# An encoder layer on eight cores: eight adaLN blocks and the weight casts move behind other stages, and three DVE operations per tile move to ACT

## The chip, the cores and the metric

The kernel runs on the eight NeuronCores of one Trainium2 chip. Each core computes one batch element alone; there is no traffic between cores. The time is the device time of the slowest core, in microseconds (us). A core has TensorE (PE, matmuls into the eight banks of PSUM), VectorE (DVE), ScalarE (ACT), GpSimd (POOL) and SyncE (SP). Here POOL and SP only issue DMA transfers: POOL those that change the type from float32 to bfloat16 and the stores of results, SP the plain ones. Each engine works through its own queue in order and waits on semaphores for the others.

## The reference

Per batch element, with S = 4096 tokens and width 1024:

```
mod = silu(c) @ w_ada + b_ada                      # 6 x 1024: sh1, sc1, g1, sh2, sc2, g2
h   = rms_norm(x) * (1 + sc1) + sh1
q, k, v, qk_m, v_m, o_m, gates = split(h @ w_in)
y_attn = attention(rope(rms_norm(q)), rope(rms_norm(k)), v)    # 8 heads, 2 KV heads, head size 64
y_mem  = bidirectional_mlstm(qk_m, v_m, o_m, gates)            # 4 heads, head size 128
x = x + g1 * (concat(y_attn, y_mem) @ w_out)
h = rms_norm(x) * (1 + sc2) + sh2
x = x + g2 * ((silu(h @ w_gate) * (h @ w_up)) @ w_down)
out = rms_norm(x)
```

`mod` is a vector of 6144 numbers. Its first 2048 (sh1 and sc1) are needed for the first `h`; the other 4096 not before the output projection.

## The kernel before

The program is written out by hand. A helper `op` (and `dma` for transfers) emits one instruction and, from lists of buffers read and written, the semaphore waits ahead of it; line 122 is where all DMAs are recorded. Two consequences matter here. A DMA that writes a buffer waits for the DMA that wrote it before: all small constants share the buffer `cB`, the eight stores to `hT_s` share `hTsB`, the weight casts share `wsB`, so each of these groups goes one transfer at a time. And several readers of one PSUM bank take turns in program order. `cx.barrier()` makes every engine wait for everything that was emitted before it.

The stages, in order:

- **Start.** `w_ada` comes in 12 blocks of 512 columns. `ada_block(n)` (L256 to L269) computes one: eight matmuls with a single output row (L260), a DVE copy of that row (L263), four tiny matmuls that turn it into four columns (L266), and a DVE add of the bias into `modT` (L268). The next block's matmuls read the same buffer `modB` that the add writes. Blocks 0 to 3 run here, alone.
- **Normalization** (L310 to L342). For each of 32 tiles of 128 tokens: load x, sum of squares on ACT (L288), Ln and Exp for the root (L290, L291), scaling on DVE (L292), eight transposes on PE (L297), and eviction with scale and shift into `hT`, on ACT (L301) for every fourth tile and on DVE (L305) for the others. Blocks 4 to 7 stand among tiles 12 to 15, blocks 8 to 11 among tiles 26 to 29. Behind the loop `hT` is stored to `hT_s` in eight transfers of 1 MB, then comes a barrier.
- **Attention projection** (L589 to L685). POOL loads the weights `watt`, SP loads the tables cos, sin, the gains and the gate bias. For each of 32 tiles: PE multiplies `hT` by `watt` (L627, L632). ACT copies q and k to `qkf` (L635, L636). DVE copies v to `Vaug` (L637), adds the gate bias (L639), squares `qkf` (L641) and sums per head (L642); ACT makes the root (L644, L645); DVE applies gains and rotation (L646 to L654), scales to `qn` (L656) and doubles k into `kd` (L660). `stage_b` transposes `qn` and `kd` on PE two tiles later, and ACT copies the result to `QT` (L672) and `KT` (L674). Most buffers exist three times.
- **Attention** (L690 to L847). POOL first issues eight casts of `w_gate` and `w_up` to bfloat16 in memory. Then 32 sets (4 head pairs x 8 query blocks) of 32 key tiles each: scores on PE (L801), Exp on ACT (L818), output on PE (L828). At a set's end DVE makes two reciprocals (L733), PE spreads them (L745), DVE multiplies into `yst` (L758), and POOL stores the two halves to `mix_s`. A barrier ends the stage.
- **mLSTM**, which reads `hT_s` again, and **output projection and FFN**, which reads `mix_s`, the cast weights and the rest of `modT`.

Of the kernel before, what the change touches and what calls it, by code (L numbers as in the profile page):

```python
# [8 lines left out]
F32 = mybir.dt.float32  # L9
BF16 = mybir.dt.bfloat16  # L10
# [7 lines left out]
NB = 8  # L18
# [115 lines left out]
def build():  # L134
# [40 lines left out]
    with ExitStack() as es:  # L175
# [5 lines left out]
        def sb(stack, name, shape, dt):  # L181
            return stack.enter_context(nc.sbuf_tensor("s_" + name, list(shape), dt))
# [26 lines left out]
        epsT = sb(es, "epsT", [128, 1], F32)  # L209
        cB = Buf()  # L210
# [15 lines left out]
        with ExitStack() as pm:  # L226
# [10 lines left out]
            cTt = sb(p0, "cTt", [128, 8], F32)  # L237
            cond = sb(p0, "cond", [128, 8], BF16)
            gmixT = sb(p0, "gmixT", [128, 8], F32)
            gffnT = sb(p0, "gffnT", [128, 8], F32)  # L240
            tmp8 = sb(p0, "tmp8", [128, 8], F32)
            badaT = sb(p0, "badaT", [128, 48], F32)
            mrow = [sb(p0, "mrow%d" % i, [1, 512], F32) for i in range(2)]
# [12 lines left out]
            def ada_block(n):  # L256
                i = n % NWA
                bk = nbank()
                for k in range(8):
                    op(PE, lambda k=k: nc.tensor.matmul(ps[bk][0:1, :], cond[:, k:k + 1], wa[i][:, k, :], start=(k == 0), stop=(k == 7)),  # L260
                       r=[modB, waB[i]], w=[psB[bk]])
# [16 lines left out]
            for n in range(4, 8):  # L278
                dma(QP, wa[n % NWA][:], wada_d[n], w=[waB[n % NWA]])
# [30 lines left out]
            with ExitStack() as p1:  # L310
# [10 lines left out]
                for tt in range(NT):  # L321
# [7 lines left out]
                    if 12 <= tt < 16:  # L329
                        ada_block(tt - 8)  # L330
                    if tt == 15:
                        for n in range(8, 12):
                            dma(QP, wa[n % NWA][:], wada_d[n], w=[waB[n % NWA]])
                    if 26 <= tt < 30:
                        ada_block(tt - 18)
                pend_b()
                for tb in range(NB):
                    dma(QS, hT_s[tb], hT[:, :, tb * 512:(tb + 1) * 512], r=hTB[tb * 4:tb * 4 + 4], w=[hTsB])
                if DEBUG:
                    dma(QS, dbg["hT"], hT[:], r=hTB)  # L340
                phase0b()
                cx.barrier()  # L342
            p0.close()
            if STOP_AFTER <= 1:
                return nc, dbg
# [242 lines left out]
            with ExitStack() as pa:  # L588
                with ExitStack() as p2:  # L589
# [31 lines left out]
                    for tt in range(NT):  # L621
# [15 lines left out]
                        op(DVE, lambda: nc.vector.tensor_copy(Vaug[:, tt, :, 0:64], ps[bkv][:, 128:256].rearrange("p (g d) -> p g d", g=2)),  # L637
# [3 lines left out]
                        op(DVE, lambda: nc.vector.tensor_tensor(out=sqb[:], in0=qkf[i][:], in1=qkf[i][:], op=ALU.mult), r=[qkfB[i]], w=[wkB])  # L641
# [5 lines left out]
                        for a in range(2):  # L647
# [12 lines left out]
                        op(DVE, lambda: nc.vector.tensor_copy(kd[i][:].rearrange("p (g u d) -> p g u d", g=2, u=2),  # L660
                                                              qn[i][:, 512:640].rearrange("p (g d) -> p g d", g=2).unsqueeze(2).broadcast_to([128, 2, 2, 64])),
# [28 lines left out]
                for q4 in range(4):  # L690
                    rs = slice(q4 * 704, (q4 + 1) * 704)
                    dma(QP, wg_s[rs, :], wg_d[rs, :], w=[wsB])
                    dma(QP, wu_s[rs, :], wu_d[rs, :], w=[wsB])
                with ExitStack() as p3:
                    NPT = 3
# [90 lines left out]
                    for it in range(N + LA):  # L786
                        if INTERLEAVE and not mdone and it % 2 == 0:
                            try:
                                next(mgen)
                            except StopIteration:  # L790
                                mdone = True
# [54 lines left out]
                    cx.banks = list(range(8))  # L846
                    cx.barrier()  # L847
# [183 lines left out]
```

How the kernel before makes its waits and increments, by code:

```python
    def wait_tok(self, tok):  # L49
        if tok is None:
            return
        sem, val = tok
        if sem is self.sem and not self.selfsync:
            return
        if self.waited.get(id(sem), 0) >= val:
            return
        self.e.wait_ge(sem.h, val)
        self.waited[id(sem)] = val
# [45 lines left out]
    def op(self, E, fn, r=(), w=()):  # L104
        ex = [b for b in r if b.excl]
        if ex:
            r = [b for b in r if not b.excl]
            w = list(w) + ex
        self._deps(E, r, w)
        inst = fn()
        E.sem.val += 1
        inst.then_inc(E.sem.h, 1)
        self._mark((E.sem, E.sem.val), r, w)
# [1 line left out]
    def dma(self, Q, out, in_, r=(), w=()):  # L115
        s = Q.sems[Q.i % len(Q.sems)]
        Q.i += 1
        E = Q.eng
        if s.val > 0:
            E.wait_tok((s, s.val))
        self._deps(E, r, w)
        inst = E.e.dma_start(out=out, in_=in_)
        s.val += 16
        inst.then_inc(s.h, 16)
        self._mark((s, s.val), r, w)
```

## Time and profile before

| | us |
|---|---|
| median of 3 runs (3946.0 to 4133.11) | 3950.32 |
| the profiled execution | 3949.9 |
| its span on the slowest core (of 3927.6 to 3948.3) | 3948.3 |
| busy in the span: PE, ACT, DVE, POOL | 2906.1, 1704.8, 1323.9, 91.7 |

Busy time is the time in which an engine has an instruction under way. These sums mix stages with different limits, so the argument goes by stages. In the timeline of the slowest core the start reaches to 75 us, the normalization and its stores to 258 us, the attention projection to 569 us, attention to 1961 us, the mLSTM to 2683 us, and the output projection and FFN to the end.

### The profile page before, as it was taken

How to read it: one execution, taken by the hardware profiler on the slowest of the kernel's cores; microseconds unless marked ns; L12 is line 12 of the kernel's file. 1: busy time of each engine (PE TensorE's matmuls, PEld its weight loads, DVE VectorE, ACT ScalarE, POOL GpSimd, SP SyncE). 2: the span in 40 equal slices, each digit the busy share in tenths (PEclk: the TensorE clock that was granted, in tenths of full speed). 3: DMA queues.
4: the chain of work that ended last, by engine and by line, in shares of the span. 5: the costliest groups of instructions: out<-in, count | busy, mean ns of one | idle time of the engine just before them, and what ended most of it. 6: DMA issues, size and time to landing. Idle time of an engine off the chain costs nothing.

```text
span 3948.3 us, 47138 instructions; the slowest of 8 cores (3927.6 to 3948.3 us)
## 1 busy us (share of the span) xinstructions
PE 2906.1 (74%) x13702; PEld 1160.0 (29%) x13702; DVE 1323.9 (34%) x2086; ACT 1704.8 (43%) x2774; POOL 91.7 (2%) x164
## 2 busy tenths in 40 slices
PE   2336557878878887887687567444988988989888
PEld 1222221212211211221144334222433434434334
DVE  1537751121121112112115554673233233233232
ACT  1512226767767776776624344342122122221221
POOL 0000000000000000000000000000000000000000
PEclk9757777888888887888788778666988989989889
DMA  7640016000000000000142212005432333333422
GB/s 132 149 137 1 1 22 98 3 3 5 3 3 5 3 3 4 4 3 3 20 114 86 43 70 74 18 6 134 138 122 92 123 113 106 118 104 108 130 91 81
DMA packets 115047, 244.42 MB, mean 62 GB/s; under 512 B 29040, under 2 KB 46832, under 8 KB 108656
## 3 DMA queue, kind: packets, MB, share of 16 engines
q1 hardware_dynamic: 83312, 178.36, 14.0%
q0 software_dynamic: 31488, 63.06, 8.5%
q8 instruction: 120, 1.97, 0.2%
q14 instruction: 127, 1.04, 0.1%
HBM read 245.70 MB, written 45.09 MB: 74 GB/s over the span
## 4 chain that ended last, share of the span: by engine, by line
PE 64%; DVE 16%; issue 7%; DMA 6%; ACT 5%; DVEq 0%; ACTq 0%; POOLq 0%; POOL 0%; SPq 0%
PE psall L828 15%; PE psall L801 8%; PE psall L946 8%; PE psall L950 8%; PE psall L963 8%; PE psall L442 4%; PE psall L745 3%; DVE s_rrow L733 3%; PE psall L927 3%; PE psall L482 2%; PE psall L454 1%; ACT s_h2T L301 1%; DMA wg_s<-w_gate 1%; PE psall L549 1%; DMA hT_s<-s_hT 1%
## 5 line engine op out<-in xcount | busy, mean ns | idle before, releaser
L818 ACT ACTIVATE s_PT<-psall 128x1024 bf16<-128x1024 f32 x1024 | 951.5, 1139 | 184.3 <-PE psall L801 183.2
L828 PE MATMUL psall<-s_PT,s_Vaug 128*65 128x512 bf16 x2048 | 668.2, 410 | 247.3 <-ACT s_PT L818 245.7
L733 DVE RECIPROCAL s_rrow<-psall 1x512 f32<-1x512 f32 x64 | 210.1, 3320 | 917.5 <-PE psall L828 917.5
L801 PE MATMUL psall<-s_QT,s_KT 64*128 64x512 bf16 x2048 | 417.5, 411 | 10.0 <-DVE s_yst L758 10.0
L946 PE MATMUL psall<-s_h2T,s_wgt 128*128 128x512 bf16 x1408 | 345.0, 389 | 53.9 <-ACT s_h2T L301 53.9
L950 PE MATMUL psall<-s_h2T,s_wut 128*128 128x512 bf16 x1408 | 337.0, 383 | 0.0
L828 PEld LDWEIGHTS psall<-s_PT,s_Vaug 128*65 128x65 bf16 x2048 | 150.3, 113 | 579.7 <-issue 579.7
L953 ACT ACTIVATE s_sg<-psall 128x512 f32<-128x512 f32 x176 | 105.1, 597 | 473.9 <-PE psall L946 470.6
L963 PE MATMUL psall<-s_wdT,s_act 128*128 128x512 bf16 x1408 | 305.2, 379 | 0.0
L954 DVE TENSOR_TENSOR s_act<-s_sg,psall 128x512 bf16<-128x512 f32 x176 | 121.0, 688 | 519.1 <-PE psall L950 499.7
L801 PEld LDWEIGHTS psall<-s_QT,s_KT 64*128 64x128 bf16 x2048 | 96.7, 94 | 451.9 <-issue 451.8
L946 PEld LDWEIGHTS psall<-s_h2T,s_wgt 128*128 128x128 bf16 x1408 | 139.7, 100 | 227.7 <-issue 69.1
L442 PE MATMUL psall<-s_hblk,s_wm 128*128 128x512 bf16 x768 | 185.7, 393 | 8.0 <-DMA s_wm<-w_in 8.0
L950 PEld LDWEIGHTS psall<-s_h2T,s_wut 128*128 128x128 bf16 x1408 | 139.2, 99 | 171.1 <-issue 8.7
L963 PEld LDWEIGHTS psall<-s_wdT,s_act 128*128 128x128 bf16 x1408 | 137.9, 98 | 166.0
L297 PE MATMUL psall<-s_ident,s_xn 128*128 128x128 bf16 x512 | 58.3, 284 | 172.4 <-DVE s_xn L292 166.0
L970 ACT ACTIVATE s_junk<-s_x2t 128x1024 bf16<-128x1024 f32 x32 | 33.8, 1056 | 276.2 <-DVE s_x2t L968 276.2
L627 PE MATMUL psall<-s_watt,s_hT 128*128 128x512 bf16 x256 | 106.0, 589 | 45.8 <-DMA s_watt<-w_in 45.8
L577 PE MATMUL psall<-s_ident,s_hn 128*128 128x128 bf16 x128 | 14.9, 308 | 156.2 <-DVE s_hn L571 156.2
L734 ACT COPY s_Osb<-psall 64x512 f32<-64x512 f32 x64 | 37.1, 579 | 214.8 <-DVE s_rrow L733 214.8
L745 PE MATMUL psall<-s_rrow,s_ones_f 1*64 1x512 f32 x128 | 116.8, 1062 | 5.6 <-DVE s_rrow L733 5.6
L758 DVE TENSOR_TENSOR s_yst<-s_Osb,psall 64x512 bf16<-64x512 f32 x64 | 43.5, 679 | 218.3 <-PE psall L745 197.1
(153 smaller groups left out, 2814.7 us busy)
## 6 DMA issues: line engine op xcount, KB each, us to landing
s_wgt<-wg_s SPq DMA_DIRECT2D x176, 256.0 KB, 2.9
s_wut<-wu_s SPq DMA_DIRECT2D x176, 256.0 KB, 2.8
s_xt<-x SPq DMA_DIRECT2D x64, 512.0 KB, 4.6
s_hblk<-hT_s SPq DMA_DIRECT2D x32, 1024.0 KB, 4.8
out<-s_ot POOLq DMA_DIRECT2D x32, 512.0 KB, 2.9
s_wa<-w_ada POOLq DMA_DIRECT2D x12, 1024.0 KB, 13.0
hT_s<-s_hT SPq DMA_DIRECT2D x8, 1024.0 KB, 4.8
s_mb<-mix_s SPq DMA_DIRECT2D x8, 1024.0 KB, 6.7
```

Source lines behind the costliest of these rows:

```text
L442: op(PE, lambda k=k: nc.tensor.matmul(ps[bk][:, :], wm[:, k, wi, :], hb_[:, k, :], start=(k == 0), stop=(k == 7)), r=[wmB, hbB], w=[psB[bk]])
L627: op(PE, lambda k=k, bq=bq: nc.tensor.matmul(ps[bq][:, :], hT[:, k, tsl], watt[:, k, 0:512], start=(k == 0), stop=(k == 7)), r=[hTB[tt], w ...
L733: op(DVE, lambda e=e, ob=ob: nc.vector.reciprocal(rrow[i][e][64:65, :], ps[ob][64:65, :]), r=[OB[i][e]], w=[rrB[i][e]])
L745: op(PE, lambda e=e: nc.tensor.matmul(ps[2 * sl + e][0:64, :], ones_f[64:65, 0:64], rrow[i][e][64:65, :], start=True, stop=True), r=[rrB[i ...
L801: op(PE, lambda e=e, hp=hp: nc.tensor.matmul(ps[2 * sl + e][:, :], KT[hp:hp + 64, g, kt * 128:(kt + 1) * 128], QT[hp:hp + 64, pr, qb * 512 ...
L818: op(ACT, lambda: nc.scalar.activation(out=PT[pi][:], in_=psall[:, sl * 1024:(sl + 1) * 1024], func=AF.Exp, scale=0.125), r=[pairB[sl]], w ...
L828: op(PE, lambda e=e, ob=ob: nc.tensor.matmul(ps[ob][0:65, :], Vaug[:, kt, g, :], PT[pi][:, e * 512:(e + 1) * 512], start=(kt == 0), stop=( ...
L927: op(PE, lambda k=k, bk=bk, hf_=hf_, ti=ti: nc.tensor.matmul(ps[bk][:, :], mb[:, k, ti * 128:(ti + 1) * 128], wo[:, k, hf_ * 512:(hf_ + 1) ...
L946: op(PE, lambda k=k, bg_=bg_, wi=wi: nc.tensor.matmul(ps[bg_][:, :], wgt[wi][:, k * 128:(k + 1) * 128], h2T[:, k, :], start=(k == 0), stop ...
L950: op(PE, lambda k=k, bu_=bu_, wi=wi: nc.tensor.matmul(ps[bu_][:, :], wut[wi][:, k * 128:(k + 1) * 128], h2T[:, k, :], start=(k == 0), stop ...
L954: op(DVE, lambda bu_=bu_, si=si, j=j: nc.vector.tensor_tensor(out=act[:, j, :], in0=sg[si][:], in1=ps[bu_][:, :], op=ALU.mult), r=[sgB[si] ...
L963: op(PE, lambda j=j, bk=bk, hs=hs, ti=ti: nc.tensor.matmul(ps[bk][:, :], act[:, j, ti * 128:(ti + 1) * 128], wdT[:, j, hs], start=(j == 0) ...
```

## The change

It does five things. The blocks 4 to 11 leave the normalization. Their weights get eight buffers of their own (`wa2`) and are loaded by POOL during attention, one every 24 steps of its loop from step 8 on; the blocks themselves come behind a barrier after attention, followed by `phase0b` (the scale for the second norm) and another barrier. The `hT_s` stores move behind the barrier that ends the normalization, so that this barrier no longer waits for them. The eight weight casts move to the steps 248, 272, 296 and 320 of the attention loop, two each. In the attention projection the copy of v, the square and the doubling of k move from DVE to ACT.

```diff
-            def ada_block(n):
-                i = n % NWA
+            def ada_block(n, wbuf=None, wbufB=None):
+                if wbuf is None:
+                    wbuf, wbufB = wa[n % NWA], waB[n % NWA]
                 bk = nbank()
...
             for n in range(4):
                 ada_block(n)
             mk_scale(scale1, 8, gmixT)
-            for n in range(4, 8):
-                dma(QP, wa[n % NWA][:], wada_d[n], w=[waB[n % NWA]])
...
                     pend_b = pb
-                    if 12 <= tt < 16:
-                        ada_block(tt - 8)
-                    if tt == 15:
-                        for n in range(8, 12):
-                            dma(QP, wa[n % NWA][:], wada_d[n], w=[waB[n % NWA]])
-                    if 26 <= tt < 30:
-                        ada_block(tt - 18)
                 pend_b()
-                for tb in range(NB):
-                    dma(QS, hT_s[tb], hT[:, :, tb * 512:(tb + 1) * 512], r=hTB[tb * 4:tb * 4 + 4], w=[hTsB])
...
-                phase0b()
                 cx.barrier()
             p0.close()
+            for tb in range(NB):
+                dma(QS, hT_s[tb], hT[:, :, tb * 512:(tb + 1) * 512], r=hTB[tb * 4:tb * 4 + 4], w=[hTsB])
...
-                        op(DVE, lambda: nc.vector.tensor_copy(Vaug[:, tt, :, 0:64], ps[bkv][:, 128:256].rearrange("p (g d) -> p g d", g=2)),
+                        op(ACT, lambda: nc.scalar.copy(out=Vaug[:, tt, :, 0:64], in_=ps[bkv][:, 128:256].rearrange("p (g d) -> p g d", g=2)),
                            r=[psB[bkv]], w=[VB])
...
-                        op(DVE, lambda: nc.vector.tensor_tensor(out=sqb[:], in0=qkf[i][:], in1=qkf[i][:], op=ALU.mult), r=[qkfB[i]], w=[wkB])
+                        op(ACT, lambda: nc.scalar.activation(out=sqb[:], in_=qkf[i][:], func=AF.Square), r=[qkfB[i]], w=[wkB])
...
-                        op(DVE, lambda: nc.vector.tensor_copy(kd[i][:].rearrange("p (g u d) -> p g u d", g=2, u=2),
-                                                              qn[i][:, 512:640].rearrange("p (g d) -> p g d", g=2).unsqueeze(2).broadcast_to([128, 2, 2, 64])),
+                        op(ACT, lambda: nc.scalar.copy(out=kd[i][:].rearrange("p (g u d) -> p g u d", g=2, u=2),
+                                                       in_=qn[i][:, 512:640].rearrange("p (g d) -> p g d", g=2).unsqueeze(2).broadcast_to([128, 2, 2, 64])),
                            r=[qnB[i]], w=[kdB[i]])
...
-                for q4 in range(4):
-                    rs = slice(q4 * 704, (q4 + 1) * 704)
-                    dma(QP, wg_s[rs, :], wg_d[rs, :], w=[wsB])
-                    dma(QP, wu_s[rs, :], wu_d[rs, :], w=[wsB])
...
                     for it in range(N + LA):
+                        if it % 24 == 8 and it // 24 < 8:
+                            n_ = 4 + it // 24
+                            dma(QP, wa2[n_ - 4][:], wada_d[n_], w=[wa2B[n_ - 4]])
+                        if it % 24 == 8 and 10 <= it // 24 < 14:
+                            q4 = it // 24 - 10
+                            rs = slice(q4 * 704, (q4 + 1) * 704)
+                            dma(QP, wg_s[rs, :], wg_d[rs, :], w=[wsB])
+                            dma(QP, wu_s[rs, :], wu_d[rs, :], w=[wsB])
...
                     cx.banks = list(range(8))
                     cx.barrier()
+                    for n in range(4, 12):
+                        ada_block(n, wa2[n - 4], wa2B[n - 4])
+                    phase0b()
+                    cx.barrier()
```

How the order of instructions moves, at the three places that the prediction speaks of. A row has the line, the operation, output and inputs, the shape, and in brackets the engines or DMA semaphores that it waits for.

ACT in the attention projection, one tile and the beginning of the next, before (`s_qkf` are the copies of q and k, `s_ss` the root):

```order
L635 COPY s_qkf1<-psall 128x512 [waits pe]
L636 COPY s_qkf1<-psall 128x128 [waits act,pe]
L644 ACTIVATE s_ss101<-s_ss101,s_epsT 128x10 [waits dve]
L645 ACTIVATE s_ss101<-s_ss101 128x10 [waits act]
L672 COPY s_QT<-psall 128x4x128 [waits pe]
L674 COPY s_KT<-psall 128x2x128 [waits act]
L635 COPY s_qkf2<-psall 128x512 [waits pe]
```

The same place with the change:

```order
L626 COPY s_qkf1<-psall 128x512 [waits pe]
L627 COPY s_qkf1<-psall 128x128 [waits act,pe]
L628 CAST s_Vaug<-psall 128x2x64 [waits act]
L632 ACTIVATE s_sqb1<-s_qkf1 128x640
L635 ACTIVATE s_ss101<-s_ss101,s_epsT 128x10 [waits dve]
L636 ACTIVATE s_ss101<-s_ss101 128x10 [waits act]
L651 COPY s_kd1<-s_qn1 128x256 [waits dve]
L663 COPY s_QT<-psall 128x4x128 [waits pe]
L665 COPY s_KT<-psall 128x2x128 [waits act]
L626 COPY s_qkf2<-psall 128x512 [waits pe]
```

Three instructions are new on ACT. The copy to `kd` waits for DVE (it reads `qn`) and stands ahead of `QT`, `KT` and the next tile's copies.

POOL's queue from the attention weights on, before (`s_watt`; `wg_s` and `wu_s` are the casts, `s_yst` a set's output):

```order
L122 DMA s_watt<-w_in 128x8x16
L122 DMA wg_s<-w_gate 64x11264
L122 DMA wu_s<-w_up 64x11264
...
L122 DMA mix_s<-s_yst00 64x512
L122 DMA mix_s<-s_yst01 64x512
```

With the change, from the same DMA on, and further on, around the first casts (`s_wa20` is the first of the eight new buffers):

```order
L122 DMA s_watt<-w_in 128x8x16
L122 DMA s_wa20<-w_ada 128x4096
L122 DMA s_wa21<-w_ada 128x4096
L122 DMA mix_s<-s_yst00 64x512
L122 DMA mix_s<-s_yst01 64x512
L122 DMA s_wa22<-w_ada 128x4096
...
L122 DMA wg_s<-w_gate 64x11264
L122 DMA wu_s<-w_up 64x11264
L122 DMA mix_s<-s_yst00 64x512
L122 DMA mix_s<-s_yst01 64x512
```

Ahead of the first set's stores there were eight casts; now there are two loads of `w_ada`. The casts follow after the seventh set's stores: two, then four in a row after the eighth set's, then two.

PE from attention to the mLSTM, with the change (`s_rrow` is a set's reciprocal, `s_LP` the mLSTM's first operand):

```order
L734 MATMUL psall<-s_rrow01,s_ones_f 64x512
L261 MATMUL psall<-s_wa20,s_cond 1x512 x8
L267 MATMUL psall<-s_ones_f,s_mrow0 128x1 x4
L261 MATMUL psall<-s_wa21,s_cond 1x512 x8
L267 MATMUL psall<-s_ones_f,s_mrow1 128x1 x4
...
L359 MATMUL psall<-s_LP,s_triu_f 128x128
```

Before, `s_LP` followed the last `s_rrow` directly; now the eight blocks with the two barriers stand between them.

## Rows read from the trace of the kernel before

**Rows 1.** Windows of the attention projection: length, then busy time by engine, clock, DMA.

```profile
281.00:569.00 288.00, 162.90 (x704) 80.57 (x704) 216.36 (x416) 67.94 (x192) 0.00 (x0) 0.71 0.00 1
```

**Rows 2.** Timeline of the normalization: start, length, instruction, [idle before <-releaser].

```profile
78.10 4.30 ACT L301 ACTIVATE s_hT<-psall,s_modT,s_scale 128x128 bf16<-128x128 bf16 x8
...
112.11 4.30 ACT L301 ACTIVATE s_hT<-psall,s_modT,s_scale 128x128 bf16<-128x128 bf16 x8
...
222.77 4.31 ACT L301 ACTIVATE s_hT<-psall,s_modT,s_scale 128x128 bf16<-128x128 bf16 x8 [5.34 <-DVE s_xn L292]
...
234.11 6.92 DVE L305 TENSOR_SCALAR s_hT<-psall,s_scale,s_modT 128x128 bf16<-128x128 bf16 x16
```

**Rows 3.** Timeline of SP's DMA queue, issues alone.

```profile
215.97 37.73 SPq L122 DMA_DIRECT2D hT_s<-s_hT  x8
258.80 0.33 SPq L122 DMA_DIRECT2D s_cos_t<-ropecos  x1
263.20 0.33 SPq L122 DMA_DIRECT2D s_sin_t<-ropesin  x1
273.89 0.33 SPq L122 DMA_DIRECT2D s_g<-g  x1
278.29 0.33 SPq L122 DMA_DIRECT2D s_gateb<-gateb  x1
```

**Rows 4.** Timeline, end of the weight load and first DVE reduction.

```profile
277.96 0.88 POOL L122 DMA_DIRECT2D s_watt<-w_in  x1 [15.98 <-DMA s_watt<-w_in]
...
287.69 0.82 DVE L642 TENSOR_REDUCE s_ss<-s_sqb 128x10 f32<-128x640 f32 x1
```

**Rows 5.** Timeline of one token tile in the attention projection.

```profile
383.80 0.82 DVE L642 TENSOR_REDUCE s_ss<-s_sqb 128x10 f32<-128x640 f32 x1
...
384.72 0.30 ACT L644 ACTIVATE s_ss<-s_ss,s_epsT 128x10 f32<-128x10 f32 x1 [6.30 <-DVE s_ss L642]
...
385.23 0.57 ACT L672 COPY s_QT<-psall 128x512 bf16<-128x512 bf16 x1
...
385.43 0.82 DVE L646 TENSOR_TENSOR s_qg<-s_qkf,s_g 128x640 f32<-128x640 f32 x1 [0.80 <-ACT s_ss L645]
...
386.15 0.59 ACT L635 COPY s_qkf<-psall 128x512 f32<-128x512 f32 x1
...
386.88 0.27 ACT L636 COPY s_qkf<-psall 128x128 f32<-128x128 f32 x1
...
390.00 0.82 DVE L656 TENSOR_TENSOR s_qn<-s_ro,s_ss 128x640 bf16<-128x640 f32 x1 [0.17 <-DVE s_ro L654]
...
390.99 0.23 DVE L660 COPY s_kd<-s_qn 128x256 bf16<-128x256 bf16 x1 [0.17 <-DVE s_qn L656]
...
392.54 0.82 DVE L642 TENSOR_REDUCE s_ss<-s_sqb 128x10 f32<-128x640 f32 x1
```

**Rows 6.** Timeline of DVE, first sets of attention.

```profile
654.26 6.57 DVE L733 RECIPROCAL s_rrow<-psall 1x512 f32<-1x512 f32 x2 [28.23 <-PE psall L828]
676.93 0.68 DVE L758 TENSOR_TENSOR s_yst<-s_Osb,psall 64x512 bf16<-64x512 f32 x1 [16.10 <-DMA mix_s<-s_yst]
...
707.89 6.57 DVE L733 RECIPROCAL s_rrow<-psall 1x512 f32<-1x512 f32 x2 [27.74 <-PE psall L828]
...
750.42 6.57 DVE L733 RECIPROCAL s_rrow<-psall 1x512 f32<-1x512 f32 x2 [28.02 <-PE psall L828]
```

**Rows 7.** Groups by line: names, shapes, count, busy us, mean ns, idle before.

```profile
L288 ACT ACTIVATE s_junk<-s_xt 128x1024 bf16<-128x1024 f32 x32 | 33.7, 1054 | 80.5 <-DVE s_xn L292 65.2 <-DMA s_xt<-x 15.3
...
L290 ACT ACT_TABLE_LOAD x1 | 1.3, 1283 | 0.1
```

**Rows 8.** Timeline of three adaLN blocks' matmuls, two alone, one among tiles.

```profile
54.64 3.57 PE L260 MATMUL psall<-s_wa,s_cond 128*1 128x512 bf16 x8 [0.52 <-DVE s_modT L268]
...
61.49 3.57 PE L260 MATMUL psall<-s_wa,s_cond 128*1 128x512 bf16 x8 [0.52 <-DVE s_modT L268]
...
140.52 1.89 PE L260 MATMUL psall<-s_wa,s_cond 128*1 128x512 bf16 x8
```

More of the change, by code:

```diff
@@ L209, in build @@
         epsT = sb(es, "epsT", [128, 1], F32)
+        cTt = sb(es, "cTt", [128, 8], F32)
+        cond = sb(es, "cond", [128, 8], BF16)
+        gmixT = sb(es, "gmixT", [128, 8], F32)
+        gffnT = sb(es, "gffnT", [128, 8], F32)
+        tmp8 = sb(es, "tmp8", [128, 8], F32)
+        badaT = sb(es, "badaT", [128, 48], F32)
+        mrow = [sb(es, "mrow%d" % i, [1, 512], F32) for i in range(2)]
         cB = Buf()
@@ L236, in build @@
             p0 = ExitStack()
[L237 to L243, printed above, removed]
             mrB = [Buf(), Buf()]
@@ L254, in build @@
                 dma(QP, wa[n][:], wada_d[n], w=[waB[n]])
-            def ada_block(n):
-                i = n % NWA
+            def ada_block(n, wbuf=None, wbufB=None):
+                if wbuf is None:
+                    wbuf, wbufB = wa[n % NWA], waB[n % NWA]
                 bk = nbank()
                 for k in range(8):
-                    op(PE, lambda k=k: nc.tensor.matmul(ps[bk][0:1, :], cond[:, k:k + 1], wa[i][:, k, :], start=(k == 0), stop=(k == 7)),
-                       r=[modB, waB[i]], w=[psB[bk]])
+                    op(PE, lambda k=k: nc.tensor.matmul(ps[bk][0:1, :], cond[:, k:k + 1], wbuf[:, k, :], start=(k == 0), stop=(k == 7)),
+                       r=[modB, wbufB], w=[psB[bk]])
                 m = n % 2
@@ L688, in build @@
                     return nc, dbg
-                for q4 in range(4):
-                    rs = slice(q4 * 704, (q4 + 1) * 704)
-                    dma(QP, wg_s[rs, :], wg_d[rs, :], w=[wsB])
-                    dma(QP, wu_s[rs, :], wu_d[rs, :], w=[wsB])
                 with ExitStack() as p3:
+                    wa2 = [sb(p3, "wa2%d" % i, [128, 8, 512], BF16) for i in range(8)]
+                    wa2B = [Buf() for _ in range(8)]
                     NPT = 3
```

## The prediction

> **What bounds the kernel now.** I read the chain of waits first, then the timeline of the stretches that the change touches, then the SP queue. The stages follow each other behind barriers and each has its own limit.
>
> The normalization stage (75 to 241 us) repeats every four token tiles. ACT evicts every fourth tile; these evictions start at 78.10 us and, two of them later, at 112.11: 17.0 us for four tiles, as long as no adaLN block stands between them [rows 2]. With the eight blocks its last ACT-evicted tile starts at 222.77 and its last DVE eviction ends at 241.03.
>
> Behind it SP is the limit. The eight hT_s stores stand in its queue behind all 32 x loads; they start at 215.97, each waits for the one before, and the next load (cos) goes out at 258.80 after a barrier [rows 3]. Then cos, sin, gains and gate bias also go one by one, since each writes the same bookkeeping buffer cB. The first DVE reduction of the attention projection comes at 287.69 [rows 4].
>
> The attention projection runs to 569 us. DVE is busy 216 of its 288 us, PE 163, ACT only 68 [rows 1]. One tile takes 8.74 us, from reduction to reduction (383.80 to 392.54) [rows 5]. DVE goes from one instruction to the next all the time, except for 0.8 us while ACT makes the root (Ln, Exp). ACT's evictions lie beside DVE's work.
>
> In attention one set of 32 key tiles takes 42.5 us (reciprocals at 707.89 and 750.42); the second set took 53.6 us (654.26 to 707.89) because DVE waited 16.10 us for a mix_s store that stood in POOL's queue behind the eight weight casts [rows 6].
>
> **The change part by part.**
>
> *Normalization without adaLN blocks.* At 17.0 us per four tiles the last ACT-evicted tile starts at 78.10 + 7 x 17.0 = 197.1 instead of 222.77, and the stage ends at 241.03 - 25.7 = 215.4 us. But this is also when the stores started before (215.97). They now come behind the barrier, so at about 216.4: the 25.7 us buy a barrier in front of the stores, and no earlier store.
>
> *Stores beside the projection weights.* Before, the stores took 258.80 - 215.97 = 42.8 us with a barrier of some 0.9, so 41.9. Now the attention weights (16 us on POOL's queue before [rows 4]) move at the same time. That price isn't in the trace. Nearest row: sin and cos are equally large (512 KB); cos had 4.4 us to itself, sin 10.7 beside these weights [rows 3]. At that ratio (2.4) stores lose 16 x (1 - 1/2.4) = 9.4 us while the weights move; I take 11, as the weights get slower too. Bounds: 0, and 16 if they simply add. SP then goes on to cos at 216.4 + 41.9 + 11 = 269.3. Its loads, sin no longer disturbed, are issued 4.4 us apart; the gate bias goes out at 282.5 and lands some 2 us later (estimate). DVE's first reduction then needs only the gate add (0.3): 284.8 against 287.69. **-3 us** (-14 to +3).
>
> The Trainium skill (DMA: Bandwidth & Descriptors, Queues, rings and completion order) says that a DMA engine takes turns between queues packet by packet. By that rule stores would lose about half of their rate, 8 us instead of 11, and the sum would be 3 us lower. The sin row speaks for a bigger loss, and I keep it.
>
> *Square and two copies from DVE to ACT.* This is where I differ from the obvious reading. The rows of ACT's order show that the copy kd of a tile now stands in ACT's queue ahead of QT, KT and all copies of the next tile, and it waits for qn, the last DVE instruction of the tile. DVE's next reduction in turn waits for ACT's Square of the next tile. So the two engines now take turns, and one tile is one loop through both [rows 5]:
> - qn to kd 1.0 (390.00 to 390.99);
> - kd 0.3 (256 columns lie between the copies of 128, 0.27, and 512, 0.59; back-to-back instructions overlap some 0.1), then QT and KT 0.92 (385.23 to 386.15);
> - the 512-column copy 0.73 (386.15 to 386.88), the 128-column copy with hand-over 0.36, V 0.2 until the Square can start;
> - Square 0.70 and hand-over 0.1. A 1024-column Square takes 1.05 [rows 7], a 512-column copy 0.57; 640 columns lie a quarter of the way;
> - reduction to Ln 0.92, Ln to the gain product 0.71 (384.72 to 385.43), from there to qn 4.57 (385.43 to 390.00).
>
> Sum 10.5 us against 8.74: +1.76 per tile, 31 times: **+55 us**. Behind the last qn ACT has two more pairs of QT and KT to do than before, of which some 0.7 us is hidden: **+1**. Bounds: Square 0.57 to 1.05, kd 0.23 (the DVE row) to 0.57: -8 to +18 us over all tiles. PE's matmuls (163 us of 288) stay hidden.
>
> *Weight casts later, w_ada loads in attention.* POOL's queue now has two w_ada loads ahead of the first pair of mix_s stores and later at most four casts between two pairs. Eight casts took from 569 us to 677 us [rows 6], 13 us each, so four in a row hold the queue some 40 us before the store behind them is issued; a pair comes every 42.5 us and a yst buffer has to be free only one set later. So the stall of 53.6 - 42.5 = 11.1 us goes and none comes in its place: **-11** (-11 to 0).
>
> *adaLN blocks after attention.* The loads are prefetched, the blocks are not: they stand behind a barrier after the last attention store and ahead of another. Nothing lies beside them. A block is a chain (8 matmuls, DVE copy, 4 small matmuls, DVE add) and the next block's matmuls wait for that add. When the blocks ran alone at the start, one took 61.49 - 54.64 = 6.85 us [rows 8]. Eight: 54.8, the scale2 pair 0.5, a barrier 0.9: **+56**. There the eight matmuls took 3.57 us; in one block inside the normalization, with PE busier just before, 1.89 [rows 8]. These fit TensorE's two levels, 1.2 and 2.4 GHz. If all eight ran at the higher, 8 x 1.68 = 13 us less: +43. I take 56: PE waits just as often here as there, and it waits before the blocks too.
>
> Sum: -3 + 55 + 1 - 11 + 56 = +98. The profiled execution took 3949.9 us (span 3948.3; the median of the runs is 3950.32, so nothing is to be corrected): **4048 us**, 2.5% slower. All bounds low: -14 + 47 + 1 - 11 + 43 = +66, 4016; all high: +3 + 73 + 1 + 0 + 56 = +133, 4083.
>
> **Rivals.**
> 1. *DVE is relieved and nothing takes its place* (not slower). Between kd at 390.99 and the reduction at 392.54 lie 1.55 us, of which only the gate add (0.1) stays: 1.45 x 31 = -45 instead of +55. 3950 - 3 - 45 - 11 + 56 = 3947: no change. It needs ACT to do the next tile's copies before qn ends, thus before kd. DVE's 216 busy us speak for it, ACT's order against it: 8%.
> 2. *The loop holds, but the blocks run at the high clock and stores and weights don't disturb each other*: the low sum, about 4016 to 4026, slower by less than 2%: 13%.
> 3. *Square costs table loads.* The Trainium skill (ScalarE: Activation LUTs, Table sets: the hidden batching unit) says that functions of different sets cost a load at every switch. Here it would be two loads of 1.28 us per tile [rows 7], 32 x 2.6 = 82 more: 4130. Against it: the normalization runs Square, Ln and Exp by turns 32 times and has one load. 2%.
> 4. *Blocks hidden as well as DVE relieved*: 3950 - 3 - 45 - 11 = 3891, even then only 1.5% faster. Faster by over 2% would need something I don't see: 2%.
>
> My forecast has 75%. Two per cent (79 us) is about what a measurement of this kernel tells from no change; the forecast's low bound lies under it. Slower by over 2%: 0.76 (forecast and rival 3); within 2%: 0.22 (rivals 1, 2 and 4); faster: 0.02. The range reaches from rival 2 to the high bounds: 4010 to 4082; rivals 1, 3 and 4 are left out.
>
> **What will show it.** In the profile of the changed kernel: the normalization ends near 215 us, and SP's stores start right behind it. The first reduction comes at 277 to 290. In the projection the spacing of reductions is near 10.5 us, DVE idles some 3 us per tile until ACT's Square, ACT idles some 6 until qn, and the stage is about 335 us long. The second attention set takes 42.5 us like the others. After the last set PE runs eight blocks 6.9 us apart, some 55 us with ACT and POOL idle. I am wrong if reductions come every 7 to 8 us (rival 1), if table loads stand beside the Square (rival 3), or if a block takes under 5 us (rival 2).

## The result and the profile after

The changed kernel takes 1.0269 times as long as the one before, 95% interval 1.0239 to 1.0300: slower by about 106 us, where 98 were predicted. Executions in which one half of the chip was disturbed are left out of this and of every ratio below, and where only such a one was profiled, stage times are of its other half. The profiled execution took 4062.54 us. In it cores 0 and 1, the slowest, spend 22 to 24 us more than the other six in the last stage (1247 to 1248 us from the first output projection matmul to the last result, the others 1224 to 1225): from 3800 to 4020 us their granted clock is 0.80 to 0.87, that of the others 0.91 to 0.98. The same two cores are late in the execution of 4068.11 us. The three that took 4042.23, 4043.23 and 4045.62 us have no late cores; they are about 96 us above the executions of before, not 106, and this should be kept in mind wherever a ratio below is compared with 1.0269. So the ledger below goes by stages and by the median of the eight cores, for both kernels; in it the prediction's terms can be read one by one.

| event (us from the start of the span, median of 8 cores) | before | after | difference |
|---|---|---|---|
| first reduction of the attention projection | 282.3 | 274.6 | -7.7 |
| last reduction | 554.1 | 599.0 | +44.9 |
| first exponential of attention | 575.5 | 622.4 | +46.9 |
| first normalizer row | 605.6 | 652.5 | +46.9 |
| last normalizer row | 1938.8 | 1978.4 | +39.6 |
| first mLSTM projection matmul | 1975.4 | 2073.1 | +97.7 |
| first output projection matmul | 2707.4 | 2803.7 | +96.3 |
| last result in SBUF | 3933.4 | 4034.1 | +100.7 |

From line to line: start -7.7, loop +52.6, its tail +2.0, attention -7.3, blocks and barriers +58.1. Behind them the last line's rise to +100.7 comes from the two late cores; the median of the other six is 4029.2, which is +95.8.

The rows that answer to those of before are of core 0 (those of before are of core 5). First the start, the timeline of SP's DMA queue after, for [rows 3]; columns: start, length, queue, instruction.

```profile
218.18 44.65 SPq L122 DMA_DIRECT2D hT_s<-s_hT  x8
262.88 0.66 SPq L122 DMA_DIRECT2D s_cos_t<-ropecos  x1
269.12 0.33 SPq L122 DMA_DIRECT2D s_sin_t<-ropesin  x1
272.77 0.33 SPq L122 DMA_DIRECT2D s_g<-g  x1
275.57 0.33 SPq L122 DMA_DIRECT2D s_gateb<-gateb  x1
```

The timeline of POOL and then of DVE after, for [rows 4]:

```profile
221.13 0.90 POOL L122 DMA_DIRECT2D s_watt<-w_in  x1 [211.62 <-issue]
236.75 0.88 POOL L122 DMA_DIRECT2D s_watt<-w_in  x1 [14.72 <-DMA s_watt<-w_in]
...
277.24 0.17 DVE L630 TENSOR_TENSOR s_GT<-psall,s_gateb 128x16 f32<-128x16 f32 x1 [58.38 <-DMA s_gateb<-gateb]
277.34 0.82 DVE L633 TENSOR_REDUCE s_ss<-s_sqb 128x10 f32<-128x640 f32 x1
```

The stores start no earlier than before (218.18 against 216.17 on core 0, 215.89 against 215.97 on core 5), although the normalization ended 22 and 26 us earlier on these cores (on core 5 its last DVE eviction ends at 215.27 instead of 241.03 [rows 2]). The first of the small loads, cos, no longer waits for the eighth store to land: it goes out at 262.88, right behind the eighth store's issue, where before a barrier held it for 5 us (253.70 to 258.80 [rows 3]). The second part of the weights, issued 10 us ahead of the first reduction before [rows 4], now goes out 40 us ahead of it. What DVE waits for is the gate bias, the last load of SP's queue.

Now the loop, the timeline of one tile after, for [rows 5]:

```profile
412.18 0.82 DVE L633 TENSOR_REDUCE s_ss<-s_sqb 128x10 f32<-128x640 f32 x1 [0.46 <-ACT s_sqb L632]
413.09 0.30 ACT L635 ACTIVATE s_ss<-s_ss,s_epsT 128x10 f32<-128x10 f32 x1 [1.01 <-DVE s_ss L633]
...
413.80 0.83 DVE L637 TENSOR_TENSOR s_qg<-s_qkf,s_g 128x640 f32<-128x640 f32 x1 [0.80 <-ACT s_ss L636]
...
418.75 0.83 DVE L647 TENSOR_TENSOR s_qn<-s_ro,s_ss 128x640 bf16<-128x640 f32 x1 [0.17 <-DVE s_ro L645]
419.66 0.40 ACT L651 COPY s_kd<-s_qn 128x256 bf16<-128x256 bf16 x1 [5.96 <-DVE s_qn L647]
419.97 0.58 ACT L663 COPY s_QT<-psall 128x512 bf16<-128x512 bf16 x1
420.64 0.37 ACT L665 COPY s_KT<-psall 128x256 bf16<-128x256 bf16 x1
420.90 0.59 ACT L626 COPY s_qkf<-psall 128x512 f32<-128x512 f32 x1
421.64 0.27 ACT L627 COPY s_qkf<-psall 128x128 f32<-128x128 f32 x1
421.99 0.27 ACT L628 CAST s_Vaug<-psall 128x128 bf16<-128x128 f32 x1
422.15 0.74 ACT L632 ACTIVATE s_sqb<-s_qkf 128x640 f32<-128x640 f32 x1
422.36 0.17 DVE L630 TENSOR_TENSOR s_GT<-psall,s_gateb 128x16 f32<-128x16 f32 x1 [2.79 <-ACT s_Vaug L628]
423.00 0.82 DVE L633 TENSOR_REDUCE s_ss<-s_sqb 128x10 f32<-128x640 f32 x1 [0.46 <-ACT s_sqb L632]
```

Read the brackets in turn: ACT idles 5.96 us until qn is done, then it works without a pause through kd, QT, KT and the next tile's copies; DVE idles 2.79 us until V is out (the gate add reads the same PSUM tile) and 0.46 until the Square is. One engine rests while the other works. This tile took 10.82 us, 0.47 of it a pause on DVE that only some tiles have; over 31 tiles the spacing is (599.0 - 274.6) / 31 = 10.46 us, against 8.77 before.

Windows of that stage after, for [rows 1] (length, busy time and count of PE, PEld, DVE, ACT, POOL, clock, DMA share, GB/s), with a second window around the blocks:

```profile
277.00:601.00 324.00, 147.72 (x638) 74.19 (x650) 173.50 (x310) 104.07 (x275) 0.00 (x0) 0.70 0.00 1
1990.00:2046.00 56.00, 41.09 (x120) 19.42 (x120) 5.89 (x14) 0.00 (x0) 0.39 (x1) 0.50 0.01 2
```

DVE was relieved as intended: its busy share fell from 75% to 54% of a stage that got longer. No engine is busy for more than 54% of it, which is what a loop of waits looks like in a table of busy time.

Attention, the timeline of DVE after, for [rows 6]: the sets are 42.5 us apart from the start.

```profile
655.22 6.57 DVE L722 RECIPROCAL s_rrow<-psall 1x512 f32<-1x512 f32 x2 [46.35 <-PE psall L825]
...
697.76 6.57 DVE L722 RECIPROCAL s_rrow<-psall 1x512 f32<-1x512 f32 x2 [28.04 <-PE psall L825]
...
740.29 6.57 DVE L722 RECIPROCAL s_rrow<-psall 1x512 f32<-1x512 f32 x2 [28.02 <-PE psall L825]
```

The blocks, the timeline of PE after, for [rows 8]:

```profile
1995.49 3.57 PE L261 MATMUL psall<-s_wa,s_cond 128*1 128x512 bf16 x8 [9.53 <-issue]
1999.99 1.83 PE L267 MATMUL psall<-s_ones_f,s_mrow 1*128 1x1 f32 x8 [0.93 <-DVE s_mrow L264]
2002.24 3.57 PE L261 MATMUL psall<-s_wa,s_cond 128*1 128x512 bf16 x8 [0.41 <-DVE s_modT L269]
...
2042.76 3.57 PE L261 MATMUL psall<-s_wa,s_cond 128*1 128x512 bf16 x8 [0.42 <-DVE s_modT L269]
...
2075.75 4.42 PE L433 MATMUL psall<-s_hblk,s_wm 128*128 128x512 bf16 x12 [14.01 <-DMA s_wm<-w_in]
```

Eight blocks 6.75 us apart, each a chain through PE and DVE with every other engine idle. All have their eight matmuls in 3.57 us, and the window around them has a granted clock of 0.50, the lower level (1.2 GHz), after PE had waited 9.53 us.

### The profile page after: what moved, and what is told of

Read it like the earlier page. It is cut to its first block, busy times and chain, and to the rows that moved or that the text cites. A ratio compares the mean times of both kernels' runs of the same rounds, so it can differ in the third digit from the quotient of the medians.

```text
span 4060.9 us, 46940 instructions; the slowest of 8 cores (4031.5 to 4060.9 us)
## 1 busy us (share of the span) xinstructions
PE 2918.6 (72%) x13551; PEld 1167.7 (29%) x13702; DVE 1286.9 (32%) x1990; ACT 1746.2 (43%) x2870; POOL 92.1 (2%) x164
## 4 chain that ended last, share of the span: by engine, by line
PE 65%; DVE 15%; ACT 8%; issue 7%; DMA 3%; DVEq 0%; ACTq 0%; SPq 0%; POOL 0%; POOLq 0%
PE psall L825 16%; PE psall L798 8%; PE psall L947 8%; PE psall L964 8%; PE psall L951 8%; PE psall L433 4%; PE psall L734 3%; DVE s_rrow L722 3%; PE psall L928 3%; PE psall L473 2%; PE psall L445 1%; ACT s_h2T L300 1%; ACT s_junk L287 1%; DMA hT_s<-s_hT 1%; PE psall L540 1%
## 5 line engine op out<-in xcount | busy, mean ns | idle before, releaser
L964 PE MATMUL psall<-s_wdT,s_act 128*128 128x512 bf16 x1383 | 315.5, 389 | 1.5
L433 PE MATMUL psall<-s_hblk,s_wm 128*128 128x512 bf16 x736 | 178.3, 392 | 15.6 <-DMA s_wm<-w_in 14.0
L658 PE MATMUL psall<-s_ident,s_qn 128*128 128x128 bf16 x128 | 18.7, 299 | 206.5 <-DVE s_qn L647 206.5
## 6 DMA issues: line engine op xcount, KB each, us to landing
s_wa<-w_ada POOLq DMA_DIRECT2D x12, 1024.0 KB, 10.5
```

The lines of the kernel that those rows point to most:

```text
L433: op(PE, lambda k=k: nc.tensor.matmul(ps[bk][:, :], wm[:, k, wi, :], hb_[:, k, :], start=(k == 0), stop=(k == 7)), r=[wmB, hbB], w=[psB[bk]])
L964: op(PE, lambda j=j, bk=bk, hs=hs, ti=ti: nc.tensor.matmul(ps[bk][:, :], act[:, j, ti * 128:(ti + 1) * 128], wdT[:, j, hs], start=(j == 0) ...
```

## The experiments

The theory: kd's place in ACT's queue, between qn of its own tile and everything of the next, makes the two engines take turns; blocks and start are separate terms. Rivals: any of the three moves costs as much, or ACT is slowed by its own added work; the blocks would cost as much elsewhere; the weights set the start. Ratios are to the kernel before, with 95% intervals; stage times are medians of eight cores.

**kd back on DVE, the rest as changed.**

```diff
-op(ACT, lambda: nc.scalar.copy(out=kd[i][:].rearrange("p (g u d) -> p g u d", g=2, u=2),
...
+op(DVE, lambda: nc.vector.tensor_copy(kd[i][:].rearrange("p (g u d) -> p g u d", g=2, u=2),
...
```

> The changed kernel with the doubling of k (kd) alone back on DVE; the square and the copy of v stay on ACT. Theory (the place of kd in ACT's queue makes DVE and ACT take turns): ACT can work ahead again, DVE is the bound with less to do than ever, the reductions come 7.3 to 7.6 us apart instead of 10.45, the projection gets about 31 x 3.0 = 93 us shorter, and the kernel ends some 10 us above the kernel before. Rival (three more instructions on ACT cost as much as they take, whatever their order): a third of the loss comes back, spacing about 9.9 us, the kernel some 85 us above the kernel before.

Measured: 1.0011 (0.9999 to 1.0023); spacing (508.4 - 276.6) / 31 = 7.48 us. Timeline of ACT in it, one tile on core 7:

```profile
357.08 0.57 ACT L663 COPY s_QT<-psall 128x512 bf16<-128x512 bf16 x1
...
358.00 0.59 ACT L626 COPY s_qkf<-psall 128x512 f32<-128x512 f32 x1
...
359.25 0.74 ACT L632 ACTIVATE s_sqb<-s_qkf 128x640 f32<-128x640 f32 x1
363.98 0.30 ACT L635 ACTIVATE s_ss<-s_ss,s_epsT 128x10 f32<-128x10 f32 x1 [3.98 <-DVE s_ss L633]
```

The next tile's evictions and its Square are done nearly 4 us before DVE's reduction has ended: ACT now waits on DVE only, and DVE no longer on ACT's Square. One instruction of 0.40 us was worth 3.0 us a tile.

**All three back on DVE:** the edit above, and

```diff
-op(ACT, lambda: nc.scalar.copy(out=Vaug[:, tt, :, 0:64], in_=ps[bkv][:, 128:256].rearrange("p (g d) -> p g d", g=2)),
+op(DVE, lambda: nc.vector.tensor_copy(Vaug[:, tt, :, 0:64], ps[bkv][:, 128:256].rearrange("p (g d) -> p g d", g=2)),
...
-op(ACT, lambda: nc.scalar.activation(out=sqb[:], in_=qkf[i][:], func=AF.Square), r=[qkfB[i]], w=[wkB])
+op(DVE, lambda: nc.vector.tensor_tensor(out=sqb[:], in0=qkf[i][:], in1=qkf[i][:], op=ALU.mult), r=[qkfB[i]], w=[wkB])
```

> The changed kernel with all three operations back on DVE. Theory: spacing 8.74 us as in the kernel before, the projection some 53 us shorter than with the change, the kernel about 50 us above the kernel before, and so slower than with kd alone moved back. Rival (load on ACT): it gets all back and is faster than the kernel with kd alone moved back.

Measured: 1.0117 (1.0087 to 1.0146), spacing (550.0 - 277.9) / 31 = 8.78 us. So the loop is back at its old pace, and what is left, some 46 us, is near the blocks less the gains at the start and in attention (58 - 8 - 7 = 43). Two of the three moves are good: without kd they gain 8.78 - 7.48 = 1.30 us a tile.

**kd alone on ACT:** the changed kernel with the last edit (V and Square back on DVE) and not the first.

> The changed kernel with the square and the copy of V back on DVE, so that of the three only kd is on ACT. Theory (kd's place alone makes the two engines take turns): the loop goes 10.2 to 10.6 us a tile, since the path from qn over kd, the copies of QT and KT, the next tile's two evictions, the square on DVE (0.82 instead of 0.74 us and one handover fewer) and the chain to the next qn is as long as before; the time is within 10 us of the changed kernel's, 1.025 to 1.029 of the time before. Rival (it is the sum of work given to ACT, or the square's wait, that slows the loop): with two of the three gone back, the spacing falls to between 8.8 and 9.6 us and the time to 1.012 to 1.020.

Measured: 1.0277 (1.0259 to 1.0295), spacing (613.5 - 277.4) / 31 = 10.84 us, a little above the expected band. kd alone costs 10.84 - 8.78 = 2.06 us a tile; the rival of the sum of work falls.

**The three moves alone in the kernel before:** the two edits above in the other direction.

> The kernel before with one part of the change alone: the square, the copy of V and kd go to ACT in the projection loop; blocks, casts and stores stay as they were. Theory (in ACT's queue kd waits for the end of a tile's chain on DVE, and the next tile's evictions wait behind it): spacing of the tiles' reductions 10.4 to 10.5 us instead of 8.77, 31 x 1.7 = 53 us slower, 1.013 to 1.014 of the time before, and the stage ends of all later stages shifted by the same 53 us. Rival (the longer loop needs the shorter front part of the program or the loads moved beside it, for instance the table loads and stores that still run in its first tiles): less than 30 us slower.

Measured: 1.0137 (1.0113 to 1.0162), spacing (603.7 - 280.5) / 31 = 10.43 us. The loop's cost doesn't depend on the rest of the change.

**kd still on ACT, but issued two tiles later.** This leaves ACT's work as it is and changes the place alone.

```diff
-                        op(ACT, lambda: nc.scalar.copy(out=kd[i][:].rearrange("p (g u d) -> p g u d", g=2, u=2),
...
                         def stage_b(i=i, tsl=tsl):
+                            op(ACT, lambda: nc.scalar.copy(out=kd[i][:].rearrange("p (g u d) -> p g u d", g=2, u=2),
...
                             bt = nbank()
```

> The changed kernel with kd still on ACT, with the square and the copy of V, but issued two tiles later, just ahead of the transposes that read it. Theory (not ACT's work but kd's place in its queue made the engines take turns): at the later place qn has long been written, so nothing stands behind kd; the loop goes at DVE's pace, 7.1 to 7.6 us a tile instead of 10.46, and the time is that of the version with kd back on DVE or a few us less: 0.998 to 1.002 of the time before. Rival (ACT's access to kd's input, or the added work on ACT itself, slows the loop): spacing 9 us or more, 1.012 or more.

Measured: 1.0056 (1.0038 to 1.0073), spacing (523.2 - 275.9) / 31 = 7.98 us. Waits of core 0 from 350 to 400 us (seven tiles; total us, times, longest):

```profile
PE psall L661 <- ACT s_kd L653: 23.6, 7, 3.9
ACT s_qkf L626 <- PE psall L618: 10.4, 6, 2.4
...
DVE s_GT L630 <- ACT s_Vaug L628: 2.8, 4, 1.3
DVE s_ss L633 <- ACT s_sqb L632: 1.8, 4, 0.5
```

The main claim holds: at another place in the same queue most of the loss is gone (10.46 to 7.98). The expected spacing and ratio were missed, and the first line shows why. kd stands behind the exponential of the current tile, its transposes wait for it on PE, and the next tile's projection matmuls queue behind those. ACT then gets that tile late. The strict order bit again, one engine further on.

**Rotary tables ahead of the stores on SP.**

```diff
-            for tb in range(NB):
-                dma(QS, hT_s[tb], hT[:, :, tb * 512:(tb + 1) * 512], r=hTB[tb * 4:tb * 4 + 4], w=[hTsB])
...
                     dma(QS, gateb[:], gateb_d, w=[cB])
+                    for tb in range(NB):
+                        dma(QS, hT_s[tb], hT[:, :, tb * 512:(tb + 1) * 512], r=hTB[tb * 4:tb * 4 + 4], w=[hTsB])
```

> The changed kernel with the eight hT_s stores emitted behind the loads of cos, sin, gains and gate bias instead of ahead of them. Theory (SP's stores hold up the tables, and only these hold up DVE): the first reduction of the projection comes at 245 to 255 us instead of 277, when the weights are there, and the kernel is about 25 us faster than with the change, some 80 us above the kernel before. Rival (the weight load or the end of the normalization sets the start): the first reduction stays above 270 us and nothing changes.

Measured: 1.0165 (1.0142 to 1.0188), first reduction at 246.6 instead of 274.6. The start was set by the queue order on SP, not by the weights. The gain is 28 us at this line and still at the start of the mLSTM (2045.6 against 2073.1); the loop is as in the changed kernel (10.47). The ratios lie 41 us apart, mostly because of the late cores: this version is 65 us above the kernel before, the changed kernel without late cores 96, which leaves 31.

**The stores ahead of the barrier again.**

```diff
+                for tb in range(NB):
+                    dma(QS, hT_s[tb], hT[:, :, tb * 512:(tb + 1) * 512], r=hTB[tb * 4:tb * 4 + 4], w=[hTsB])
                 cx.barrier()
             p0.close()
-            for tb in range(NB):
...
```

> The changed kernel with the eight stores of the normalized activations issued ahead of the barrier again, as in the kernel before; the rest as in the changed kernel. Theory (the normalization got 16 us shorter without the blocks, but with all eight stores behind the barrier the rotary tables queue behind them on SP, so the gain was not passed on): seven of the eight stores run beside the last evictions, the tables land 20 to 25 us earlier, the first reduction comes at 246 to 258 us instead of 275, bounded by the weight load, and the whole is 17 to 28 us faster than the changed kernel: 1.019 to 1.023 of the time before. Rival (the barrier itself waits for the last store, or the stores delay the loads of x): first reduction at 268 us or later, 1.025 or more.

Measured: two runs of 4029.97 and 4029.80 us against a mean of 3945.55 for the kernel before, 1.0214 (too few for an interval). The ratio lies in the expected band, but against the changed kernel without late cores the gain is 12 us, not 17 to 28, and the first reduction, at 266.2, came later than expected (the rival had it later still). Timelines of SP's queue and of POOL in it:

```profile
197.89 35.86 SPq L122 DMA_DIRECT2D hT_s<-s_hT  x8
238.43 0.33 SPq L122 DMA_DIRECT2D s_cos_t<-ropecos  x1
```

```profile
241.12 0.90 POOL L122 DMA_DIRECT2D s_watt<-w_in  x1 [231.57 <-issue]
258.67 0.88 POOL L122 DMA_DIRECT2D s_watt<-w_in  x1 [16.65 <-DMA s_watt<-w_in]
```

The stores did start 20 us earlier, but the barrier holds everything behind it until the last has landed, and the weights, issued at 241 instead of 221, came last. I had left that wait out. Against the kernel before, the changed order starts the projection 7.7 us earlier, this one 16.1, and the small loads put first 35.7.

**Blocks in the projection loop.** One weight buffer, half a block at a time in every third tile, none after attention. To make room the Square writes into the buffer of the rotation's result; `phase0b` moves too, and the second barrier goes; these lines are not shown.

```diff
+                        if tt % 3 == 2 and tt // 3 < 8:
+                            n = 4 + tt // 3
+                            ada_a(n, wab, wabB)
+                            if n + 1 < 12:
+                                dma(QP, wab[:], wada_d[n + 1], w=[wabB])
+                        if tt % 3 == 2 and 1 <= tt // 3 < 9:
+                            ada_b(3 + tt // 3)
...
-                    for n in range(4, 12):
-                        ada_block(n, wa2[n - 4], wa2B[n - 4])
```

Here ada_a is a block's eight matmuls and its copy, ada_b its four small matmuls and its add.

> The changed kernel with the eight late adaLN blocks in the attention projection: one in every third tile, its four tiny matmuls and its bias add three tiles later, one weight buffer loaded by POOL there, and the square's output in the buffer of the rotation's result to make room. Theory (the blocks cost 58 us after attention only because nothing lies beside them): here they fit into PE's and DVE's waits, cost 0 to 7 us, and the kernel is 50 to 58 us faster than with the change, some 50 us above the kernel before. Rival (a block costs its place wherever it stands, 25.7 / 8 = 3.2 us each as in the normalization before): only 32 us faster, some 75 above the kernel before.

Measured: 1.0114 (1.0085 to 1.0144), 45 us above the kernel before, so about 51 less than the changed kernel without late cores. From the last normalizer row to the first mLSTM matmul it is 36 to 38 us on cores 4 to 7, where the changed kernel has 94.7 and the one before 36.6. The spacing stays at 10.45; the start comes 12 us later (first reduction at 286.4), since the first block's weight load now also runs beside the stores (on core 5 the eight issues take 50.0 instead of 43.9 us).

**Weight casts in front of attention again.**

```diff
+                for q4 in range(4):
+                    rs = slice(q4 * 704, (q4 + 1) * 704)
+                    dma(QP, wg_s[rs, :], wg_d[rs, :], w=[wsB])
+                    dma(QP, wu_s[rs, :], wu_d[rs, :], w=[wsB])
                 with ExitStack() as p3:
...
-                        if it % 24 == 8 and 10 <= it // 24 < 14:
...
```

> The changed kernel with one part undone: the eight cast copies of the feed-forward weights are issued ahead of the attention again, as in the kernel before. Theory (those copies hold back the second set of the attention by the 11 us that the trace of before shows, and nothing else): the second and third normalizer rows come 53 and 42 us after the one ahead of them instead of twice 42.5, the attention is 7 to 11 us longer, and the whole 7 to 11 us slower than the changed kernel: 1.029 to 1.030 of the time before. Rival A (the weight loads of the moved blocks, issued in the attention, cost there as much as the casts did, so that the stall's end is worth nothing net): no more than 3 us slower than the changed kernel. Rival B (the late casts collide with something later): equal to the changed kernel or faster, under 1.027.

Measured: 1.0305 (1.0280 to 1.0330), 24 us above the changed kernel without late cores. The size was missed, and the row as well: it is the third normalizer row that comes late, 66.1 to 70.3 us after the second, and attention takes 2006.5 - 654.5 = 1352.0 us instead of 1325.9. (That the ratio falls so near the expected band is due to the late cores.) POOL's timeline in it, core 0:

```profile
700.29 0.50 POOL L122 DMA_DIRECT2D wu_s<-w_up  x1 [12.53 <-DMA wg_s<-w_gate]
700.79 1.07 POOL L122 DMA_DIRECT2D s_wa<-w_ada  x2
701.84 0.56 POOL L122 DMA_DIRECT2D mix_s<-s_yst  x1
729.02 0.55 POOL L122 DMA_DIRECT2D mix_s<-s_yst  x1 [26.62 <-DMA mix_s<-s_yst]
```

The last cast and two of the moved block loads stand ahead of the first store, which lands 27 us after its issue; DVE waits for its buffer. So the two edits to this queue belong together: with the block loads added and the casts left in place, the stall is 26.1 us, 19 more than it was (7.3).

**Late casts alone in the kernel before.**

```diff
-                for q4 in range(4):
...
+                        if it % 24 == 8 and 10 <= it // 24 < 14:
+                            q4 = it // 24 - 10
...
```

> The kernel before with one part of the change alone: the eight cast copies of the feed-forward weights move from the front of the attention to late places in it. Theory (in the kernel before the store of the first set stands in POOL's queue behind the casts, which run one after the other and end at about 657 us, and the third set waits for that store's buffer): the first normalizer rows are 42 to 43 us apart without the one of 50 to 54, the attention 7 to 11 us shorter, 0.997 to 0.998 of the time before. Rival (late casts land later than the feed-forward part needs them, or collide with the stores there): no gain, 1.000 or more.

Measured: 0.9982 (0.9968 to 0.9995); attention 1326.1 instead of 1333.2 us, -7.1.

**The repairs together:** kd on DVE, tables first, blocks in the projection, casts late.

> The changed kernel with three repairs at once: kd back on DVE, the loads of the rotary tables ahead of the stores of the normalized activations on SP, and the eight blocks in the projection loop, half a block at a time, instead of behind the attention. Theory (the three costs lie in separate places and add): of the changed kernel's +106 us, 102 go with kd, 41 with the tables, 61 with the blocks; but the blocks now ride in a loop that DVE bounds without slack, where eight times two small evictions and some PE work cost 5 to 15 us of it, and the weight load that the blocks need early takes about 12 us of the earlier start: about 75 to 100 us faster than the kernel before, 0.975 to 0.981. Spacing 7.5 to 7.9 us, first reduction at 250 to 262 us. Rival (the blocks' loads and PE work in the shorter loop delay each third tile by a block's whole 7 us, which the slower loop hid in the earlier experiment): spacing 9 us and more, gain under 50 us, 0.987 or more.

Measured: 0.9794 (0.9771 to 0.9818); first reduction 247.2, spacing (483.0 - 247.2) / 31 = 7.61. With the small loads first, the block's weight load no longer costs anything at the start, and the blocks cost 0.13 us a tile.

**And one tag split.** The gain product reads the projected row alone, yet it waited 0.80 us a tile for the exponential, since both were recorded under one buffer tag. The reduction (its output) and the logarithm change in the same way as the exponential.

```diff
-op(ACT, lambda: nc.scalar.activation(out=ss10[:], in_=ss10[:], func=AF.Exp, scale=-0.5), r=[wkB], w=[wkB])
+op(ACT, lambda: nc.scalar.activation(out=ss10[:], in_=ss10[:], func=AF.Exp, scale=-0.5), r=[ssB], w=[ssB])
...
-r=[wkB], w=[qnB[i]])
+r=[wkB, ssB], w=[qnB[i]])
```

> The version with kd on DVE, tables first and blocks in the projection, and one more edit: the sum of squares gets a dependency tag of its own, so that the multiplication by the gain no longer waits for the logarithm and the exponential on ACT, which it does not read. Theory (DVE bounds that loop, and the 0.8 us a tile that it waits for the exponential are the only idle time in it): spacing 7.6 less 0.8, so 6.8 to 7.0 us, 19 to 25 us faster than without the edit: 0.973 to 0.975 of the time before. Rival (another wait takes its place, of the last multiplication for the exponential or of the reduction for the square): spacing over 7.3 us, 0.977 or more.

Measured: 0.9745 (0.9717 to 0.9773), its runs 3846.68 to 3848.12 us: the fastest version here, 2.5% under the kernel before. Spacing (459.9 - 245.1) / 31 = 6.93. Timeline of DVE in it, core 0:

```profile
356.91 0.81 DVE L654 TENSOR_REDUCE s_ss<-s_ro 128x10 f32<-128x640 f32 x1
357.83 0.83 DVE L658 TENSOR_TENSOR s_qg<-s_qkf,s_g 128x640 f32<-128x640 f32 x1
...
362.82 0.82 DVE L668 TENSOR_TENSOR s_qn<-s_ro,s_ss 128x640 bf16<-128x640 f32 x1 [0.24 <-PE psall L644]
```

The product starts 0.1 us after the reduction ends; before, it was 0.8.

## Why the prediction came out

*Start: -3 predicted, -7.7 measured.* The mechanism was right: the stores start no earlier, and the gate bias lands last. Two pieces were too big. From the first store to cos the sum had 41.9 + 11 = 52.9 us; it was 262.88 - 218.18 = 44.7 on core 0 and 44.0 on core 5. First, the 41.9 held the landing of the eighth store, some 5 us, for which cos waits no longer. Second, the price of stores beside the weights was put at 11, by the ratio of the two table loads: the eight issues span 36.6 us before and 44.8 after (medians of eight cores), so the price was 8. The rule of turns packet by packet of the Trainium skill (DMA: Bandwidth & Descriptors, Queues, rings and completion order), from which the prediction had estimated 8, agrees with that sum.

*Loop: +55 predicted, +52.6 measured.* 10.5 us a tile were put together from rows, 10.46 came. Of its pieces the Square was 0.74 (0.70 taken), the step from qn to kd 0.91 (1.0), from kd to QT 0.31 (0.3). That the place of kd is the cause, and not the work moved, is shown by three runs that agree: taken back alone it gives 3.0 us a tile, moved alone it costs 2.1, moved to another place in the same queue it gives 2.5. The first rival, that DVE is relieved and nothing takes its place, had the right price for another kernel: -1.45 a tile was its number, and with kd left on DVE the other two moves gave -1.30.

*Stall: -11 predicted, -7.3 measured,* and -7.1 with that edit alone. The rows were those of core 5, where the second set took 53.6 us; on the other cores of the same execution it took 48.9 to 52.5. The size was one core's (on core 5 attention did get 11.3 us shorter), the sign was right. The prediction had seen the moved block loads in the same queue and taken them as harmless: they are, but only because the casts had left it (with both in the queue the stall is 26.1 us).

*Blocks: +56 predicted, +58.1 measured.* The spacing is 6.75 us (6.85 taken), so eight blocks are 54.0. Around them lie 4 us where the sum had 1.4: the first block starts 5.5 us after the last store's issue, while before the change the next weight load went out 2.6 us after it. For what these 3 us are the rows name no releaser. The window's granted clock of 0.50 settles the choice between the two levels: all blocks ran at the lower. The third rival, table loads beside the Square, falls too: ACT goes from the copies to the Square, the logarithm and the exponential with no load between them.

The sum of the terms was +98, and the stage table has +97.7 where the last of them ends. That agreement is partly luck: the start and the loop were put 4.7 and 2.4 us too high, the stall, the blocks and the tail 3.7, 2.1 and 1.0 too low, and these nearly cancel. It is also an agreement of medians: on core 5, whose rows the prediction read, the start is -13.2 us and that line +86.2.

## What to carry to other kernels

Before moving an instruction to a less busy engine, write down what stands behind it in that engine's queue and what it waits for; 0.40 us of copy cost 3 us a tile because the next tile's evictions stood behind it. A stage in which no engine is more than about half busy, each waiting on the other by turns, needed another order here, not less work. And a stage that ends earlier is only worth what the next queue hands on: look at which load lands last, and issue the small ones first.

## What the runs showed of the hardware

Beside a 1.5 MB weight load of 15.6 us on another queue the issues of the eight 1 MB stores spanned 44.8 us instead of 36.6. Nearly all of that fell on one store: on every core a single one took 12.9 to 15.0 us from issue to landing, where the median of the eight is 4.8 to 5.2 and the longest before was 7.0. A copy of 256 bf16 columns took 0.40 us on ACT and 0.23 on DVE [rows 5]; the 640-column Square took 0.74 us on ACT against 0.82 for a DVE product of the same width: the price of the moved work was never the question.
